# Gate and up weight slots of the wide phases multiplied together, k-tile by k-tile

## The edit

In all bodies of the wide phases but the first, an up slot's step now does both slots of its pair: it waits for the weights of both, and then goes through the k-tiles, with six products for the gate and six for the up slot at each. The gate's step is empty. Each slot keeps its own PSUM banks, and it still reports its end (`slot_used`) with its own last product. The programs of the other engines are unchanged.

```diff
+    def pair_step(i, u):
+        pair = [Slot(phase, i, u - 1), Slot(phase, i, u)]
+        for v, slot in enumerate(pair):
+            slot.out_pair = slot.pair
+            weights_ready(slot)
+            pe.wait_ge(k.scaled, i * RING + (u - 1 + v + phase.evac0 - RING + 1))
+        for kt in range(DT):
+            for slot in pair:
+                op = products(k, pe, phase, slot, kt, kt, k.x_hl, kt == 0, kt == DT - 1)
+                if kt == DT - 1:
+                    op.then_inc(k.slot_used, 1)
+
     def step(i, u):
         if isinstance(i, int) and i == 0 and (u < RING - 1 or not whole_first):
             return
+        if phase.kind == "gu" and not (isinstance(i, int) and i == 0):
+            if u % 2:
+                pair_step(i, u)
+            return
         slot = Slot(phase, i, u)
         slot.out_pair = slot.pair
```

## The program it belongs to

```python
def swiglu(x, w_gate, w_up, w_down):            # D_FF = 2816
    return (jax.nn.silu(x @ w_gate) * (x @ w_up)) @ w_down
...
    for layer in range(DEPTH):                  # DEPTH = 2
        nw = norm_w[layer]
        f = swiglu(rms_norm(h, nw[0]), ffn_w_gate[layer, 0], ffn_w_up[layer, 0], ffn_w_down[layer, 0])
        h = h + 0.5 * rms_norm(f, nw[1])
        ...                                     # token mixer of the layer
        f = swiglu(rms_norm(h, nw[4]), ffn_w_gate[layer, 1], ffn_w_up[layer, 1], ffn_w_down[layer, 1])
        h = h + 0.5 * rms_norm(f, nw[5])
```

## The kernel as it stood

| quantity | value |
|---|---|
| median of three runs | 2236.66 us (2235.32 to 2239.92) |
| profiled execution, its time and its span | 2238.05 us, 2236.3 us |
| TensorE busy (PE), weight loads (PEld) | 2173.0 us (97%), 2050.6 us (92%) |
| VectorE, ScalarE busy | 1013.6 us (45%), 760.5 us (34%) |
| mean granted TensorE clock | 0.987 of full |
| share of the chain of waits: L591, L603 | 67%, 10% |

### Its profile

How to read it: one execution, slowest core, us unless ns; L and a number is a source line. 1 busy time by engine, 2 the same in 40 slices (tenths; PEclk the granted TensorE clock), 3 DMA queues, 4 the chain that set the end, 5 groups by cost and what they waited for, 6 DMA issues and landing times.

```text
span 2236.3 us, 38348 instructions
## 1 busy us (share of the span) xinstructions
PE 2173.0 (97%) x16050; PEld 2050.6 (92%) x16050; DVE 1013.6 (45%) x1385; ACT 760.5 (34%) x1232; POOL 111.1 (5%) x105
## 2 busy tenths in 40 slices
PE   6999999999989899999999999999999999999998
PEld 5999999998989889999999999999998788888887
DVE  5544422666475364444216444421663346444423
ACT  3322222335433443222224322222352454222222
POOL 2000000100032100000000000000000010000000
PEclk9999999999899999999999999999999999999999
DMA  3333332321110113323321333332232122333232
GB/s 100 104 93 87 98 117 81 74 77 43 44 39 1 46 50 104 94 85 104 104 84 48 103 94 92 97 104 75 64 86 67 47 58 84 94 94 94 93 113 76
DMA packets 328447, 179.69 MB, mean 80 GB/s; under 512 B 15834, under 2 KB 323329, under 8 KB 328351
## 3 DMA queue, kind: packets, MB, share of 16 engines
q1 hardware_dynamic: 326992, 175.30, 27.0%
q0 software_dynamic: 1024, 2.86, 0.5%
q10 hardware_dynamic: 334, 0.14, 0.0%
HBM read 176.16 MB, written 2.12 MB: 80 GB/s over the span
## 4 chain that ended last, share of the span: by engine, by line
PE 93%; DVE 3%; ACT 2%; DMA 1%; issue 1%; POOL 0%; ACTq 0%; DVEq 0%; POOLq 0%
PE psum L591 67%; PE psum L603 10%; PE psum L791 5%; PE psum L2226 1%; DVE w_hl L514 1%; PE psum L1781 1%; PE psum L2243 1%; PE psum L2693 0%; PE psum L1756 0%; PE psum L657 0%; DMA rows_vec<-dn_norm_w 0%; PE psum L2709 0%; PE psum L2704 0%; DMA stage<-even_w_in 0%; PE psum L1741 0%
## 5 line engine op out<-in xcount | busy, mean ns | idle before, releaser
L591 PE MATMUL psum<-x_hl,w_hl 128*128 128x264 f32 (+1 forms) x9120 | 1242.9, 299 | 9.3 <-DVE w_hl L514 3.8
L591 PEld LDWEIGHTS psum<-x_hl,w_hl 128*128 128x128 f32 x9120 | 1187.4, 190 | 60.7 <-issue 12.1
L514 DVE TENSOR_TENSOR w_hl<-stage,w_hl 128x1024 fp32r<-128x1024 f32 (+1 forms) x310 | 396.0, 1277 | 366.3 <-ACT w_hl L507 366.2
L507 ACT ACTIVATE w_hl<-stage 128x1024 fp32r<-128x1024 f32 (+1 forms) x310 | 339.8, 1097 | 234.3 <-PE psum L591 92.1
L591 PE MATMUL psum<-acts,w_hl 128*128 128x264 f32 x2376 | 288.9, 284 | 0.0
L591 PEld LDWEIGHTS psum<-acts,w_hl 128*128 128x128 f32 x2376 | 288.6, 188 | 0.0
L1332 DVE TENSOR_TENSOR t_both<-psum,rinv 128x528 f32<-128x528 f32 (+1 forms) x88 | 61.9, 703 | 303.4 <-PE psum L591 303.4
L1134 ACT ACTIVATE acts<-t_both 128x528 f32 (+3 forms) x88 | 56.6, 643 | 399.5 <-DVE t_both L1335 399.5
L603 PE MATMUL psum<-x_hl,w_hl 128*128 128x264 f32 (+1 forms) x1344 | 175.6, 290 | 6.8 <-DVE w_hl L514 4.6
L603 PEld LDWEIGHTS psum<-x_hl,w_hl 128*128 128x128 f32 x1344 | 169.6, 193 | 10.1 <-DVE w_hl L514 5.0
L1326 DVE TENSOR_TENSOR t_both<-psum,rinv 128x528 f32<-128x528 f32 (+1 forms) x88 | 61.9, 703 | 182.6 <-PE psum L591 182.5
(11 more groups left out here) (325 smaller groups left out, 1322.2 us busy)
## 6 DMA issues: line engine op xcount, KB each, us to landing
stage<-ffn_w_gate SPq DMA_DIRECT2D x88, 512.0 KB, 3.8
stage<-ffn_w_up SPq DMA_DIRECT2D x88, 512.0 KB, 3.8
stage<-ffn_w_down SPq DMA_DIRECT2D x48, 704.0 KB, 4.7
stage<-odd_w_in SPq DMA_DIRECT2D x24, 512.0 KB, 3.9
stage<-ffn_w_down SPq DMA_DIRECT2D x22, 512.0 KB, 3.4
stage<-even_w_in SPq DMA_DIRECT2D x18, 512.0 KB, 4.2
stage<-even_w_out SPq DMA_DIRECT2D x8, 512.0 KB, 3.7
stage<-odd_w_out SPq DMA_DIRECT2D x8, 512.0 KB, 3.6
```

Source lines behind the costliest of these rows:

```text
L507: act.activation(weights(core.w_hl[:, slot.ring, 0, :], *kind), weights(core.stage[:, slot.stage, :], *kind), ACT.Copy).then_inc(core.w_hi, 1)
L514: dve.tensor_tensor(weights(core.w_hl[:, slot.ring, 1, :], *kind), weights(core.stage[:, slot.stage, :], *kind), weights(core.w_hl[:, slot ...
L591: op = pe.matmul(out, lhs, moving[:, moved, kt, t0:t0 + n], start=first and part + moved == 0, stop=last and part == 1)
```

## A guess before measuring

TensorE, busy 97% of the span, was taken to set the time where the change acts. Added to 2237 us, 114 us for 76 pairs and 13 us for three first pairs gave 2363 us, 8 in 10 between 2335 and 2392.

## Timing with the edit

New time over old: 1.0657, so slower.

| | before | after |
|---|---|---|
| median | 2237.04 us (2235.32 to 2239.92, 4 runs) | 2384.43 us (2381.87 to 2387.08, 4 runs) |
| ratio, 95% interval | | 1.0657 [1.0643, 1.0671] |
| span of the profiled execution | 2236.3 us | 2380.1 us |
| TensorE busy | 2173.0 us (97%) | 2202.3 us (93%) |
| VectorE, ScalarE busy | 1013.6 us, 760.5 us | 1006.8 us, 766.8 us |

The account below looks back on a forecast made before the run.

Parts of the forecast that it names:

- The wait of a pair: Start of each joint pair: TensorE waits for the up slot's low split, 1.84 + 0.13 + about 0.04 - 0.73 = 1.3 us.
- what the emptied pipeline costs: TensorE's drained pipeline at each pair's wait: about 0.2 us by estimate, making 1.5 us a pair.
- later pairs: 19 pairs in each of four phases, each 1.5 us longer: 76 x 1.5 = 114 us.
- The first pair of a phase: First looped pair of three phases also awaits slot 5's split, over at 838.73 instead of 834.20: 3 x 4.5 = 13 us.
- The rival: VectorE finishes the up slot's split before the previous pair ends, so time stays 2237 us; chance of same 0.03.

## Review

### Why the prediction was right, and short by 21 us

**The cause.** The change made the kernel 147 us slower (2384.43 against 2237.04 us) because TensorE waits at the start of every joint pair for the low weights of the up slot. VectorE makes them behind the scaling of the previous pair's gate slot, and interleaved, that gate slot ends only six products before its pair does. With the low split moved ahead of the gate's scaling on VectorE, and nothing else touched, the interleaved kernel took 2266.07 us. That is the causal test: 118 of the 147 us hang on the place of one instruction in VectorE's order. With the joint wait kept but the two slots multiplied in sequence, so that the gate ends 5.8 us early as it used to, the kernel took 2262.28 us: the joint wait costs little as long as the gate ends early. The other way round, with the slots interleaved and the joint wait taken apart, so that the up slot waits only at its own first product, the kernel still took 2323.37 us: interleaving costs 87 us without a joint wait, and the joint wait adds 61 us to it.

**The wait of a pair.** The prediction put the chain from one gate to the next pair at 1.84 us of scaling and split on VectorE, 0.13 us until TensorE starts and 0.04 us until VectorE starts, less the 0.73 us of six products that run beside it: 1.3 us of waiting. The profile shows 1.21 to 1.30 us. For what the emptied pipeline costs, the prediction added 0.2 us by estimate. Measured, the distance of the pairs grew from 11.600 to 13.183 us in the first wide phase, from 11.60 to 13.22 us in the second and third, and from 11.147 to 12.734 us in the last one with its 512-column products. So a wait costs 1.58 to 1.62 us, about 0.3 us more than it shows as idle time. Rows account for most of the surplus: the last product's 0.28 us is no longer overlapped by its successor, against a step of 0.121 us, which makes 0.16 us, and 0.073 us is what interleaving costs even without a wait (11.673 against 11.600 us). The remaining 0.1 us is not explained. With 19 later pairs in each of the four phases that makes 122 us where 114 was forecast.

The Trainium skill says, in the table at the head of its page "TensorE: Matmul & The Clock Gate", that the queues of ScalarE and VectorE are strictly first in, first out. The trace agrees: VectorE stood idle for 8.10 us in front of a gate's scaling, and for the last 6.4 us of them the high part that the split behind it needs was done.

**The first pair of a phase: the mis-sized term.** The prediction gave 4.5 us of further waiting each to three phases, 13 us in all (13.6 before it was rounded down), and nothing to the first wide phase. From the sums of squares ahead of a wide phase to the last slots of the down phase behind it, the four stretches of the chain of waits are 35.7, 36.7, 38.1 and 36.7 us longer than before, 147 us together; less the 122 us of the later pairs, the first pairs cost 25 us. With the products in sequence, where these waits are nearly all that is left, the same stretches were 27 us longer. The 4.5 us themselves were right: in the last three phases the first pair waited 5.16, 5.15 and 5.97 us, against 0.63, 0.63 and 1.53 us before. Two things had been missed. First, the first wide phase waits as well, 3.84 us: there VectorE takes a reciprocal of 3.45 us and works through the first gate and up slot and the scaling of the next gate before it comes to the split of the first joint pair's up slot, and the one slot that TensorE still multiplies meanwhile lasts only 6.0 us. Second, a long wait costs twice. After 5.16 us without a product the granted clock was 0.50 (1.2 GHz) and the next 96 products took 13.28 us, against 11.93 us behind a wait of 1.29 us, where the granted clock stayed at 1.00. The first pairs of the four phases took 13.43, 13.28, 14.68 and 13.56 us, against 11.93 us (11.42 us in the last phase) behind a short wait: 7.7 us together, which the sum left out without a reason.

The Trainium skill, on the page "TensorE: Matmul & The Clock Gate", Part 1, has it that "the default state is throttled, and activity releases the throttle"; the 0.50 behind the long wait and its return to 1.00 agree.

**The rival.** The prediction's way to be not slower was that VectorE has the split done before the previous pair ends, as its idle time would allow. It did have the time, and with the split moved ahead it did just that; but the change left VectorE's program as it was, and its order does not bend to an idle engine.

**The sum.** Later pairs 122 us and first pairs 25 us make 147 us, as measured; the forecast had 114 + 13 = 127 us, so both terms were too small, the second by half, and the 2384 us lie in its range of 2335 to 2392. (The two profiled executions differ by 143.8 us in their spans: outside these four stretches the kernel after was 3.5 us shorter there.)

### What to carry to other kernels

Before you interleave two units of work on the engine that sets the time, look at what the other engines do between the end of the first unit and the start of the next two: finishing two slots together takes away the slack that the first one's early end gave. Work that a helper engine does ahead belongs, in its program order, in front of the work that waits for the current result; one instruction moved ahead of a wait gave back 118 of 147 us here. A joint wait is priced by the later of its two events, and where the later one hangs on the unit just finished, the wait comes again in every round; to take the joint wait apart helped less here (61 of 147 us), because the second unit starts only six products behind the first.

### What the runs showed that was not expected

- Interleaving two slots without any wait still made a pair 0.073 us longer (11.673 us with the low split moved ahead, against 11.600 us before, over 17 and 16 intervals, granted clock 1.00 in both), though products, weight loads and their shapes are the same. The cause stays open.
- After a wait of 5.16 us the granted clock was 0.50 for the first products behind it, while waits of 1.2 to 1.3 us before every pair, 16 of them between 90 and 300 us of the trace, left it at 1.00 over that whole stretch.
